# A two-layer encoder on eight cores: the first layer norm's vectors as one row that TensorE spreads into PSUM, the first loads in another order, one low half moved to GpSimd

## The chip, the cores and the metric

The kernel runs on one Trainium2 chip, on 8 cores as one program. Cores 0 to 3 work on the prompt sequence and cores 4 to 7 on the sample sequence. Each core has five engines with an instruction queue of its own: PE (TensorE), DVE (VectorE), ACT (ScalarE), POOL (GpSimd) and SP (SyncE, which here only issues transfers), and 16 DMA engines that move data from HBM. Semaphores order the queues against each other. The metric is the device time of the slowest core in microseconds (us), as the median of several runs.

## The reference

All matrices are float32. What is computed, cut down:

```python
x = layer_norm(x, ln0_g, ln0_b)                 # x: 256 tokens x 1024
for i in range(2):                              # DEPTH = 2
    h = x @ w_in[i]                             # -> qa, ka, va, qb, kb, vb
    oa = global_axial_attention(qa, ka, va, q_norm[i], k_norm[i], ang2d)
    ob = window_sink_attention(qb, kb, vb, sink[i], ang1d)
    o = concat([rms_norm(oa, out_norm_a[i]), rms_norm(ob, out_norm_b[i])])
    x = layer_norm(ALPHA * x + o @ w_out[i], ln1_g[i], ln1_b[i])
    g, v = split(x @ w_up[i])                   # 2 x 2816
    ffn = (gelu(conv3(g, conv_w[i]) + conv_b[i]) * v) @ w_down[i]
    gate = sigmoid(x @ w_ple_gate[i] + b_ple_gate[i])
    x = layer_norm(ALPHA * x + ffn + gate * (p[i] @ w_ple[i]), ln2_g[i], ln2_b[i])

def layer_norm(x, g, b):
    mu = mean(x); var = mean((x - mu) ** 2)
    return (x - mu) * rsqrt(var + 1e-5) * g + b
```

The change is at the very first line, `layer_norm(x, ln0_g, ln0_b)`, and in what is loaded around it.

## The kernel before

Each core computes layer 0 for all 256 tokens of its sequence (two tiles of 128, `t` = 0 and 1), and layer 1's keys and values for all tokens but the rest of layer 1 for its own 64 tokens alone. The weights come as a stream of slots of 128 x 1024 float32 (512 KB), in one fixed order: of layer 0 first `kv` (keys and values, 4 slots, numbers 0 to 3), `qa` (slots 4 to 7), `qb` (8 to 11), then the output projection (from slot 12), and so on.

In layer 0 a product is made of three passes with parts of float32: ACT rounds a slot to its high half (`w_hi`, L877), POOL (L863) or DVE (L1211, where `lo_on_vector` says so) subtracts it from the slot and gets the low half (`w_lo`), and PE adds high x high, low x high and high x low (L1504 to L1506). A step `("split", 0, s)` of the plan stands for the two halves of slot `s`. The activations are treated alike: PE turns a normed tile (L1559, the step `xt`), ACT makes `xt_hi` (L892) and DVE `xt_lo` (L1233).

One list, `PLAN`, gives the order of all steps; each engine walks it and runs what is its own, so each queue is in order. SP issues the transfers in its own order: first x tile 0, the two vectors of the first norm, slot 0, x tile 1, slots 1 to 4, then tables (`rope_sb`, `masks`, `cols`, `sel`, `place_sb`, `gains`, `p_in`), then slot 5 and onward. Five landing places (`raw`, RAW = 5) are reused: slot `s` is issued once the low half of slot `s` - 5 is made. Ahead of slot 12 SP also issues the three vectors of the next norm. The split halves have six places (RING = 6): ACT makes the high half of slot `s` only after PE has used slot `s` - 6.

The first norm (steps `ln0_stats` and `ln0`) runs on DVE tile by tile: statistics (L1064 to L1068), a power on POOL (L827), then two passes over two half rows each: (x - mean) x gain into PSUM (L1073) and x rstd + bias back into `x` (L1078). Gain and bias stand in SBUF in `ln_g` and `ln_b`, each loaded as one HBM row of 4 KB that is spread to all 128 partitions by the transfer itself (L752, L753: 512 KB written for each). `WARM` counts small products of the identity that PE runs where it has nothing to do (L1544): 24 ahead of the first `xt` and 10 behind it; each float32 product is two MATMUL instructions in the trace.

## Time and profile before

| what | value |
|---|---|
| median of 3 runs | 520.9 us (519.47 to 522.04) |
| the profiled execution, its own time | 520.28 us |
| its span, on the slowest core (4) | 518.5 us |
| spans of the other cores | 512.8 to 516.5 us |
| PE busy on core 4 | 473.9 us (91%) |
| DVE, ACT, POOL busy | 248.5, 213.1, 235.7 us |
| mean granted TensorE clock, cores | 0.967 to 0.975 |
| chain that ended last: PE, DMA, DVE, ACT, POOL | 75%, 7%, 7%, 5%, 2% |

The span runs from the first to the last instruction of a core; the profiled execution's own time is 1.8 us more than its longest span. A share of the chain says which engine held up the end, and not how busy it was: DMA is 7% of that chain though its engines work through most of the span. The times that follow are microseconds from the start of the core's span.

### The profile page before, as it was taken

How to read it: one execution, taken by the hardware profiler on the slowest of the kernel's cores; microseconds unless marked ns; L12 is line 12 of the kernel's file. 1: busy time of each engine (PE TensorE's matmuls, PEld its weight loads, DVE VectorE, ACT ScalarE, POOL GpSimd, SP SyncE). 2: the span in 40 equal slices, each digit the busy share in tenths (PEclk: the TensorE clock that was granted, in tenths of full speed). 3: DMA queues.
4: the chain of work that ended last, by engine and by line, in shares of the span. 5: the costliest groups of instructions: out<-in, count | busy, mean ns of one | idle time of the engine just before them, and what ended most of it. 6: DMA issues, size and time to landing. Idle time of an engine off the chain costs nothing.

```text
span 518.5 us, 8637 instructions; the slowest of 8 cores (512.8 to 518.5 us)
## 1 busy us (share of the span) xinstructions
PE 473.9 (91%) x3345; PEld 374.3 (72%) x3345; DVE 248.5 (48%) x522; ACT 213.1 (41%) x411; POOL 235.7 (45%) x144
## 2 busy tenths in 40 slices
PE   5799757899999999999999999999968999998893
PEld 5688545678789999999999888878437445455662
DVE  3875887655848546643344521158355141031303
ACT  1454478554446536555555534321146110041300
POOL 1848549527699948796773534542103100000000
PEclk9799998799999999999999999999986999999998
DMA  8969503122646785565556466588999469999990
GB/s 228 291 219 269 154 0 124 40 81 85 201 142 182 231 286 182 194 214 171 184 188 197 157 207 201 190 282 239 302 335 342 163 243 270 281 357 338 329 336 22
DMA packets 31589, 109.63 MB, mean 211 GB/s; under 512 B 3693, under 2 KB 4925, under 8 KB 31549
## 3 DMA queue, kind: packets, MB, share of 16 engines
q1 hardware_dynamic: 31549, 109.08, 66.0%
q8 instruction: 27, 0.44, 0.4%
q14 instruction: 13, 0.11, 0.1%
HBM read 108.80 MB, written 0.26 MB: 210 GB/s over the span
## 4 chain that ended last, share of the span: by engine, by line
PE 75%; DMA 7%; DVE 7%; ACT 5%; POOL 2%; issue 2%; DVEq 1%; SPq 0%; ACTq 0%
PE ps L1504 16%; PE ps L1506 16%; PE ps L1505 16%; PE ps L1539 7%; DMA raw<-in_weights_dram 7%; PE ps L1534 5%; PE ps L1809 5%; POOL w_lo L863 2%; PE ps L1656 1%; ACT probs L956 1%; PE ps L1684 1%; PE ps L1632 1%; ACT w_hi L877 1%; PE ps L1804 1%; PE ps L1582 1%
## 5 line engine op out<-in xcount | busy, mean ns | idle before, releaser
L863 POOL TENSOR_TENSOR w_lo<-raw,w_hi 128x1024 fp32r<-128x1024 f32 x78 | 191.6, 2474 | 77.8 <-ACT w_hi L877 77.2
L877 ACT ACTIVATE w_hi<-raw 128x1024 fp32r<-128x1024 f32 x100 | 105.0, 1056 | 93.8 <-PE ps L1506 65.1
L1506 PE MATMUL ps<-xt_hi,w_lo 128*128 128x256 f32 x352 | 99.6, 283 | 0.0
L1504 PE MATMUL ps<-xt_hi,w_hi 128*128 128x256 f32 x352 | 99.6, 283 | 0.0
L1505 PE MATMUL ps<-xt_lo,w_hi 128*128 128x256 f32 x352 | 99.6, 283 | 0.0
L1504 PEld LDWEIGHTS ps<-xt_hi,w_hi 128*128 128x128 f32 x352 | 67.6, 192 | 0.0
L1505 PEld LDWEIGHTS ps<-xt_lo,w_hi 128*128 128x128 f32 x352 | 67.6, 192 | 0.0
L1506 PEld LDWEIGHTS ps<-xt_hi,w_lo 128*128 128x128 f32 x352 | 67.6, 192 | 0.0
L1211 DVE TENSOR_TENSOR w_lo<-raw,w_hi 128x1024 fp32r<-128x1024 f32 x22 | 34.5, 1569 | 50.1 <-ACT w_hi L877 50.1
L827 POOL TENSOR_TENSOR ln_r<-ln_r,half_neg 128x1 f32<-128x1 f32 (+1 forms) x8 | 4.4, 554 | 109.8 <-DVE ln_r L1195 90.8
L1504 PE MATMUL ps<-w_hi,xt_hi 128*128 128x512 f32 x96 | 38.6, 403 | 1.8 <-issue 1.0
L857 POOL TENSOR_TENSOR probs<-probs,den 128x512 f32<-128x512 f32 (+1 forms) x25 | 22.0, 887 | 39.8 <-DVE den L1300 39.8
L1397 DVE SCALAR_TENSOR_TENSOR h_new<-ps,cols,h_new 128x255 f32<-128x255 f32 x44 | 21.2, 481 | 35.9 <-ACT h_new L1030 34.3
L1506 PE MATMUL ps<-w_hi,xt_lo 128*128 128x512 f32 x96 | 37.7, 393 | 0.0
L1505 PE MATMUL ps<-w_lo,xt_hi 128*128 128x512 f32 x96 | 37.7, 392 | 0.0
L1506 PE MATMUL ps<-w_hi,h_lo 128*128 128x512 f32 x88 | 34.9, 397 | 0.0
L1504 PE MATMUL ps<-w_hi,h_hi 128*128 128x512 f32 x88 | 34.9, 396 | 0.0
L1505 PE MATMUL ps<-w_lo,h_hi 128*128 128x512 f32 x88 | 34.9, 396 | 0.0
L1045 ACT ACTIVATE h_new<-h_new 128x256 f32<-128x256 f32 (+1 forms) x28 | 11.6, 414 | 42.7 <-DVE h_new L1397 33.6
L1406 DVE SCALAR_TENSOR_TENSOR h_new<-ps,cols,h_new 128x64 f32<-128x64 f32 x44 | 9.5, 277 | 33.6 <-ACT h_new L1038 33.2
L1504 PEld LDWEIGHTS ps<-w_hi,xt_hi 128*128 128x128 f32 x96 | 18.3, 191 | 6.3 <-issue 1.2
L1656 PE MATMUL ps<-ident,probs 128*128 128x128 f32 x82 | 15.4, 308 | 6.1 <-POOL probs L857 6.1
(231 smaller groups left out, 824.6 us busy)
## 6 DMA issues: line engine op xcount, KB each, us to landing
raw<-in_weights_dram SPq DMA_DIRECT2D x118, 512.0 KB, 4.6
raw_w<-in_weights_dram SPq DMA_DIRECT2D x36, 512.0 KB, 18.2
raw_h<-in_weights_dram SPq DMA_DIRECT2D x15, 512.0 KB, 14.6
raw_xt<-in_weights_dram SPq DMA_DIRECT2D x12, 512.0 KB, 18.7
raw_x<-in_weights_dram SPq DMA_DIRECT2D x6, 512.0 KB, 18.3
raw_p<-in_weights_dram SPq DMA_DIRECT2D x5, 512.0 KB, 7.7
ln_g<-in_vectors_dram SPq DMA_DIRECT2D x4, 512.0 KB, 8.1
ln_b<-in_vectors_dram SPq DMA_DIRECT2D x4, 512.0 KB, 9.8
```

Source lines behind the costliest of these rows:

```text
L857: pool.tensor_tensor(blocks, blocks, den_of(l, g).unsqueeze(2).to_broadcast([P, q, SEQ]), ALU.mult).then_inc(p_norm.sem, 1)
L863: pool.tensor_tensor(w_lo[:, RING_AT[s], :], landing_place(s), w_hi[:, RING_AT[s], :].bitcast(F32), ALU.subtract).then_inc(lo_pool.sem, 1)
L877: act.activation(w_hi[:, RING_AT[s], :], landing_place(s), ACT.Copy).then_inc(w_hi_done.sem, 1)
L1211: dve.tensor_tensor(w_lo[:, RING_AT[s], :], landing_place(s), w_hi[:, RING_AT[s], :].bitcast(F32), ALU.subtract).then_inc(lo_dve.sem, 1)
L1397: ins = dve.scalar_tensor_tensor(out=dst, in0=src, scalar=conv_w(l, 2 * a, j), in1=dst, op0=ALU.mult, op1=ALU.add)
L1504: pe.matmul(out, a[0], b[0], start=first, stop=False, skip_group_check=loose)
L1505: pe.matmul(out, a[0], b[1], start=False, stop=False, skip_group_check=loose)
L1506: return pe.matmul(out, a[1], b[0], start=False, stop=last, skip_group_check=loose)
L1534: ins = pe.matmul(ps[0:R, bank, :], left[:, first + i, :], w[:, i, :], start=starts and i == 0, stop=stops and i == 1)
L1539: return [pe.matmul(ps[n * OWN:(n + 1) * OWN, bank, at], left, pair[n], start=first, stop=last) for n in range(2)]
L1656: ins = pe.transpose(ps[:, bank, at:at + P], probs[:, g % 4, i * 256 + kb * P:i * 256 + (kb + 1) * P], ident[:, :])
L1809: ins = pe.matmul(ps[32 * c:32 * c + 32, bank, 0:width], xot[:, k, at:at + 32], w[:, ki, c * width:(c + 1) * width], start=first, stop=last)
```

## The change

The first norm's gain and bias are loaded as two rows on one partition (8 KB in all) and PE spreads them over 128 partitions into PSUM: four products of a row of ones with a 512-wide piece of the rows, into banks 6, 7 (gain) and 2, 3 (bias). DVE reads them from there, and writes the centred rows into `x` in place of PSUM. The new step `("vectors", 0)` stands first in the plan. Slot 0, x tile 1, slots 1 to 4 and what the rotary tables need (`rope_sb`, layer 0's `gains`) are issued in another order; the other tables come behind slot 4. `lo_on_vector` loses its entry for `kv`, so that the low half of slot 1 is made by POOL and not by DVE. The statistics of tile 1 (`ln0_stats`, 0, 1) stand one step later in the plan, and the small products of PE are fewer. The wait for the tables and the copy into `place_sb` move from DVE's work behind `xt` to the first score maximum.

```diff
-WARM = (24, 10, 5)
+WARM = (2, 4, 5, 4)
@@ lo_on_vector
-        return {"kv": i == 1, "qa": i in (1, 3), "down": i % 2 == 1, ...
+        return {"qa": i in (1, 3), "down": i % 2 == 1, ...
@@ plan
-    steps = [("ln0_stats", 0, 0), ("ln0", 0, 0)] + [("split", 0, s) for s in range(RING - 1)]
+    steps = [("vectors", 0), ("ln0_stats", 0, 0), ("ln0", 0, 0)] + [("split", 0, s) for s in range(RING - 1)]
...
-    at = steps.index(("split", 0, 1))
+    at = steps.index(("split", 0, 1)) + 1
@@ SP
-            for t in range(TT):
-                sp.dma_start(x[:, t, :], x_seq[t * P:(t + 1) * P, :]).then_inc(x_landed[t], 16)
-                if t == 0:
-                    load_norm(0, first_norm_landed)
-                    load(0)
-            for s in range(1, RAW):
-                load(s)
-            for dst, src in ((rope_sb, rope), (masks, mask), (cols, columns), (sel, select)):
...
+            sp.dma_start(x[:, 0, :], x_seq[0:P, :]).then_inc(x_landed[0], 16)
+            sp.dma_start(first_rows[:, :, :], vectors[0:2].unsqueeze(0)).then_inc(first_norm_landed, 16)
+            load(0)
+            sp.dma_start(x[:, 1, :], x_seq[P:2 * P, :]).then_inc(x_landed[1], 16)
+            load(1)
+            load(2)
+            sp.dma_start(rope_sb[:, :, :, :], rope).then_inc(rope_landed, 16)
+            load(3)
+            sp.dma_start(gains[:, 0, :], bcast(rows[0])).then_inc(rope_landed, 16)
+            load(4)
+            for dst, src in ((masks, mask), (cols, columns), (sel, select)):
...
@@ DVE, the step ln0
-                    centred = ps[:, 2:4, :].rearrange("p a n -> p (a n)")
-                    dve.wait_ge(first_norm_landed, 32)
-                    norm_apply(x[:, t, :], centred, x[:, t, :], ("ln0_stats", l, t)).then_inc(ln_done.sem, 1)
+                    gain, bias = (ps[:, first:first + 2, :].rearrange("p a n -> p (a n)") for first in (HEAD, SCORE))
+                    dve.wait_ge(vectors_made, 1)
+                    norm_apply(x[:, t, :], x[:, t, :], x[:, t, :], ("ln0_stats", l, t), gain, bias).then_inc(ln_done.sem, 1)
@@ PE
+                if kind == "vectors":
+                    pe.wait_ge(first_norm_landed, 16)
+                    for i, bank in enumerate(BANKS[step]):
+                        ins = pe.matmul(ps[:, bank, :], ones_row[:, :], first_rows[:, i // 2, i % 2 * 512:(i % 2 + 1) * 512], start=True, stop=True)
+                    ins.then_inc(vectors_made, 1)
+                    keep_warm(WARM[3], 0)
```

On SP, from its first transfer to the first slot that waits for a landing place, there stood before:

```order
L756 DMA x<-in_x_seq_dram 128x1024
L752 DMA ln_g<-in_vectors_dram 128x1024
L753 DMA ln_b<-in_vectors_dram 128x1024
L745 DMA raw<-in_weights_dram 128x1024
L756 DMA x<-in_x_seq_dram 128x1024
L745 DMA raw<-in_weights_dram 128x1024 x4
L763 DMA rope_sb<-in_rope_dram 128x768
L763 DMA masks<-in_mask_dram 128x768
```

and now:

```order
L762 DMA x<-in_x_seq_dram 128x1024
L763 DMA first_rows<-in_vectors_dram 1x2048
L752 DMA raw<-in_weights_dram 128x1024
L765 DMA x<-in_x_seq_dram 128x1024
L752 DMA raw<-in_weights_dram 128x1024 x2
L768 DMA rope_sb<-in_rope_dram 128x768
L752 DMA raw<-in_weights_dram 128x1024
L770 DMA gains<-in_rows_dram 128x136
L752 DMA raw<-in_weights_dram 128x1024
L773 DMA masks<-in_mask_dram 128x768
```

The two transfers of 512 KB each behind x tile 0 are gone and one of 8 KB stands there; `rope_sb` and one `gains` moved ahead of slots 3 and 4.

On DVE, from the first norm's second pass on tile 0 to the same pass on tile 1, there stood before:

```order
L1078 SCALAR_TENSOR_TENSOR x<-ps,ln_r,ln_b 128x512 x2
L1064 BN_STATS bn<-x 128x6 x2
L1066 BN_AGGR mv<-bn 128x2
L1068 TENSOR_SCALAR ln_r<-mv 128x1
L1211 TENSOR_TENSOR w_lo<-raw,w_hi 128x1024
L1233 TENSOR_TENSOR xt_lo<-ps,xt_hi 128x4x128 x2
L1073 SCALAR_TENSOR_TENSOR ps<-x,mv,ln_g 128x512 x2
```

and now:

```order
L1090 SCALAR_TENSOR_TENSOR x<-x,ln_r,ps 128x512 x2
L1074 BN_STATS bn<-x 128x6 x2
L1076 BN_AGGR mv<-bn 128x2
L1078 TENSOR_SCALAR ln_r<-mv 128x1
L1245 TENSOR_TENSOR xt_lo<-ps,xt_hi 128x4x128 x2
L1085 SCALAR_TENSOR_TENSOR x<-x,mv,ps 128x512 x2
L1090 SCALAR_TENSOR_TENSOR x<-x,ln_r,ps 128x512 x2
```

The low half of slot 1 left this place (it stands on POOL now, behind that of slot 0), and each pass of the norm has one operand in PSUM and one in SBUF where the first one had two in SBUF.

On PE, from its first instruction to the first product of layer 0's keys and values, the queue now reads:

```order
L1560 MATMUL ps<-ident 128x128 x2
L1573 MATMUL ps<-first_rows,ones_row 128x512 x4
L1560 MATMUL ps<-ident 128x128 x4
L1582 MATMUL ps<-ident,x 128x128 x8
L1560 MATMUL ps<-ident 128x128 x4
```

Before, 24 of the small products stood ahead of the eight transposes and 10 behind them, and nothing else.

## Rows read from the trace of the kernel before

**Rows 1.** Chain of waits, core 4, 0 to 60 us: start, duration, what.

```profile
15.41 15.19 DMA raw<-in_weights_dram
...
30.62 1.07 ACT w_hi L877
...
40.08 10.64 DMA raw<-in_weights_dram
...
51.70 0.59 ACT k_split L924
...
56.38 0.63 PE ps L1612 x4
```

**Rows 2.** Chain of waits, core 0, 14 to 56 us.

```profile
17.75 5.25 DVE ps L1073 x2
...
23.96 1.47 PE ps L1559 x8
25.44 0.43 PE ps L1504
...
28.38 0.23 PE ps L1505
...
33.72 1.07 ACT w_hi L877
...
37.91 9.40 DMA raw<-in_weights_dram
```

**Rows 3.** Timeline of DVE, core 4: start, duration, instruction, idle time before and its releaser.

```profile
4.14 1.29 DVE L1064 BATCH_NORM_STATS2 bn<-x 128x6 f32<-128x512 f32 x2 [4.14 <-DMA x<-in_x_seq_dram]
...
10.46 1.42 DVE L1073 SCALAR_TENSOR_TENSOR ps<-x,mv,ln_g 128x512 f32<-128x512 f32 x2 [4.52 <-DMA ln_b<-in_vectors_dram]
11.96 1.41 DVE L1078 SCALAR_TENSOR_TENSOR x<-ps,ln_r,ln_b 128x512 f32<-128x512 f32 x2
...
15.47 1.23 DVE L1211 TENSOR_TENSOR w_lo<-raw,w_hi 128x1024 fp32r<-128x1024 f32 x1 [0.40 <-ACT w_hi L877]
...
17.81 5.33 DVE L1073 SCALAR_TENSOR_TENSOR ps<-x,mv,ln_g 128x512 f32<-128x512 f32 x2
23.22 1.41 DVE L1078 SCALAR_TENSOR_TENSOR x<-ps,ln_r,ln_b 128x512 f32<-128x512 f32 x2
```

**Rows 4.** DMA rate, core 4, 3 to 15 us, in 40 slices of 0.3 us.

```profile
GB/s 287 355 109 55 14 41 41 191 191 218 0 0 0 246 82 259 150 137 205 410 396 423 396 410 423 437 410 423 437 396 423 423 423 396 423 369 396 396 314 369
```

**Rows 5.** Transfers issued at 1 to 3 us, core 4: KB, us from issue to landing.

```profile
ln_g<-in_vectors_dram SPq DMA_DIRECT2D x1, 512.0 KB, 7.9
```

**Rows 6.** Timeline of PE, core 4.

```profile
3.31 7.22 PE L1544 MATMUL ps<-ident 128*128 128x128 f32 x48 [3.31 <-POOLq L821]
...
17.70 0.48 PE L1504 MATMUL ps<-w_hi,xt_hi 128*128 128x512 f32 x1
...
24.12 1.94 PE L1559 MATMUL ps<-ident,x 128*128 128x128 f32 x8 [3.44 <-DVE x L1078]
25.71 0.78 PE L1504 MATMUL ps<-w_hi,xt_hi 128*128 128x512 f32 x1
```

**Rows 7.** Stretches, core 4, line L1544 alone: PE busy (count), weight loads, granted clock.

```profile
3.30:6.50 3.20, 3.19 (x15) 3.19 (x16) 1.00 1.17 114
7.00:10.50 3.50, 3.50 (x32) 3.34 (x30) 1.00 1.00 300
```

**Rows 8.** Stretch, core 4: busy PE, PEld, DVE, ACT, POOL, granted clock, DMA.

```profile
13.00:16.00 3.00, 3.00 (x17) 2.76 (x15) 2.45 (x6) 1.61 (x3) 2.88 (x2) 0.59 1.06 359
```

**Rows 9.** Timeline of PE, core 4: float32 products 512 wide, layer 1.

```profile
365.94 7.03 PE L1534 MATMUL ps<-raw_p,xot 128*66 128x512 f32 x16
```

**Rows 10.** Timeline of DVE, core 4, 200 to 212 us.

```profile
203.06 0.42 DVE L1416 TENSOR_TENSOR h_new<-h_new,ps 128x256 f32<-128x256 f32 x1 [0.55 <-ACT h_new L1045]
203.40 2.50 DVE L1428 TENSOR_TENSOR h_lo<-h_new,h_hi 128x256 fp32r<-128x256 f32 x1
```

**Rows 11.** Timeline of POOL, core 4, 200 to 212 us.

```profile
198.29 14.79 POOL L863 TENSOR_TENSOR w_lo<-raw,w_hi 128x1024 fp32r<-128x1024 f32 x6
```

More of the change, by code:

```diff
@@ L359, in banks_of @@
         kind, l = step[:2]
-        if kind == "win" and step[4] == 0:
+        if kind == "vectors":
+            banks[step] = (HEAD, HEAD + 1, SCORE, SCORE + 1)
+        elif kind == "win" and step[4] == 0:
             banks[step] = (win_bank(*step[1:4]),)
@@ L477, in encoder @@
         h_own = sb("h_own", [P, FT, OWN])
+        with nc.sbuf_tensor("first_rows", [1, 2, D], F32) as first_rows:
+            pass
         ple = sb("ple", [P, TT, D])
@@ L526, in encoder @@
         first_norm_landed = landing("first_norm_landed")
+        rope_landed = landing("rope_landed")
         fixed_landed = landing("fixed_landed")
@@ L550, in encoder @@
         ln_done = signal("ln_done", "ln0", "ln1", "ln2")
+        vectors_made = landing("vectors_made")
         turned_half = signal("turned_half", "xt", "xt1")
@@ L753, in load_norm @@
                 sp.dma_start(ln_b[:, :], bcast(vectors[first + 1])).then_inc(sem, 16)
-            for t in range(TT):
-                sp.dma_start(x[:, t, :], x_seq[t * P:(t + 1) * P, :]).then_inc(x_landed[t], 16)
-                if t == 0:
-                    load_norm(0, first_norm_landed)
-                    load(0)
-            for s in range(1, RAW):
-                load(s)
-            for dst, src in ((rope_sb, rope), (masks, mask), (cols, columns), (sel, select)):
-                sp.dma_start(dst[:, :, :] if dst is not rope_sb else dst[:, :, :, :], src).then_inc(fixed_landed, 16)
+            sp.dma_start(x[:, 0, :], x_seq[0:P, :]).then_inc(x_landed[0], 16)
[9 more added lines that the diff above has]
+            for dst, src in ((masks, mask), (cols, columns), (sel, select)):
+                sp.dma_start(dst[:, :, :], src).then_inc(fixed_landed, 16)
             sp.dma_start(place_sb[0:R, 0:R], place).then_inc(fixed_landed, 16)
-            for l in range(DEPTH):
-                sp.dma_start(gains[:, l, :], bcast(rows[l])).then_inc(fixed_landed, 16)
+            sp.dma_start(gains[:, 1, :], bcast(rows[1])).then_inc(fixed_landed, 16)
             sp.dma_start(p_in[:, :, :], p_seq.rearrange("(t p) n -> p t n", p=P)).then_inc(p_landed[0], 16)
@@ L1068, in norm, with norm_apply @@
                 return dve.tensor_scalar(ln_r[0:n, :], mv[0:n, 1:2], eps, None, ALU.add)
-            def norm_apply(src, centred, out, step):
+            def norm_apply(src, centred, out, step, gain=None, bias=None):
                 n = src.shape[0]
+                if gain is None:
+                    gain, bias = ln_g[0:n, :], ln_b[0:n, :]
                 for b in range(2):
                     dve.scalar_tensor_tensor(out=half_row(centred, b), in0=half_row(src, b), scalar=mv[0:n, 0:1],
-                                             in1=half_row(ln_g[0:n, :], b), op0=ALU.subtract, op1=ALU.mult)
+                                             in1=half_row(gain, b), op0=ALU.subtract, op1=ALU.mult)
                 dve.drain()
@@ L1276, in _ @@
                     n = ROWS[l]
+                    if (l, g) == (0, 0):
+                        dve.wait_ge(fixed_landed, 16 * 5)
+                        dve.tensor_copy(place_sb[0:R, R:R + 1], place_sb[0:R, 0:1])
                     if g == 0:
@@ L1457, in freed @@
                     return [xt_split.after(step)] + ([xt_hi_done.after(step)] if kind == "own" else [])
+                if kind == "vectors":
+                    return [ln_done.after(("ln0", 0, 1))]
                 if kind == "own_rows":
@@ L1552, in _ @@
                 lasts = bool(last_slots[step])
-                if kind == "xt" or (kind == "xt1" and l == 0):
+                if kind == "vectors":
+                    pe.wait_ge(first_norm_landed, 16)
[3 more added lines that the diff above has]
+                    keep_warm(WARM[3], 0)
+                elif kind == "xt" or (kind == "xt1" and l == 0):
                     t = step[2]
```

9 lines of the change are left out of this document (5 added, 4 removed).

## The prediction

> **What bounds the kernel now.** I read the page's chain first. PE holds 75% of it and is busy for 91% of the span, but nearly all of DMA's 7%, and most of what DVE, ACT and POOL hold, lies at the start. So the change works on the one stage in which PE is not the bound, and the question is how many microseconds of the first 56 it takes away and whether they stay away. Then I read the chain of the first 60 us on two cores, since they are held up by different things.
>
> On core 4, the slowest, the chain is one of loads [rows 1]. Slot 5 is issued at 15.41 and takes 15.19 us to land, since all that was issued before it is served first; only then ACT makes its high half, POOL comes to slots 6 and 8, and that frees the place for slot 13, issued at 40.08. ACT runs in order and stands at slot 13's split until 50.7, so the keys' split (51.70), the second rotation on DVE and the transposes of that rotation on PE (56.38) all come late. On core 0 [rows 2] the chain goes through DVE's first norm on tile 1 (5.25 us), PE's transposes (23.96) and PE's products up to the ACT split at 33.72, which waits until PE has used slot 2. Behind that the chain is the same: a load issued at 37.91 that takes 9.40. A gain must therefore come out of both: the products must start earlier, and slot 5 must land earlier.
>
> Next the queues of that stage. DVE waits until 10.46 for `ln_b`, though x was there at 4.14 [rows 3]. The two vectors are slow to load: the rate is high while x lands, then for 17 slices of 0.3 us (3.6 to 8.7) it averages some 114 GB/s, and from there on it is near 410 [rows 4]. On tile 1 the first pass of the norm takes 5.33 us where tile 0's took 1.42 [rows 3]; the difference lies under POOL's low halves. PE makes 12 products from 17.70 to 20.68, stands idle for 3.44 us waiting for that norm, and takes up its products again at 25.71 [rows 6].
>
> **The vectors.** The 8 KB of rows stand in the queue behind x, whose landing ends DVE's wait at 4.14 [rows 3]; a landing together with x is the lower end. The upper end is the landing of `ln_g`, issued at the same place: 1.19 + 7.9 = 9.1 [rows 5]. I take 4.4, since 8 KB are a sixty-fourth of x's load. Then PE makes four float32 products 512 wide, which are eight MATMUL instructions as the small ones are two each (48 for 24) [rows 6]. One such instruction took 7.03 / 16 = 0.43 us [rows 9], at the full clock. PE starts slow: in its first 3.2 us it began 15 small ones, later 32 in 3.5 us [rows 7], so at first one takes twice as long, whatever the clock column says there. Bounds for eight: 3.4 us (all at the higher of the two levels, 2.4 GHz) and 6.9 (all at 1.2). I take 5.2, half of them at either level, since PE has run for only about a microsecond by then. The spread vectors are ready at 9.6 (bounds 7.5 and 16). DVE's wait of before ended at 10.46: **0.9 us** gained. Behind DVE's new wait stand both tiles' norms; behind PE's, everything.
>
> The Trainium skill (DMA: Bandwidth & Descriptors, Rules for kernel authors) speaks against a load of this shape: an outermost dimension of fewer than 16 leaves the whole transfer to at most that many of the 16 engines. By it these two rows would go through two engines, 4 KB each; no row here shows which engines took a transfer. At the 32 KB per engine that x needs, that is an eighth of x's transfer time for those two, and the sum would not move by more than 0.2 us.
>
> **Tile 0.** From 10.46 to the first product at 17.70 were 7.24 us. Out of that come the low half of slot 1 (1.23 us) and the 0.40 us that DVE waited for its high half [rows 3]. The rest stays: two passes, tile 1's statistics, one `xt_lo`. So 5.6 us from the vectors to the first product: 15.2, **2.5 us** earlier in all. The passes themselves I leave at their 0.71 us a half row: `x<-ps,ln_r,ln_b` has the same mix, one operand in PSUM and one in SBUF [rows 3]. Their upper bound, 2.7 us, is the pass with both operands in SBUF under POOL. I take the lower, because the row most like the new ones, `h_new<-h_new,ps`, took 0.42 us for 256 columns while POOL ran low halves without a pause, and beside it the one with two SBUF operands took 2.50 [rows 10, 11].
>
> **Tile 1.** That same contention goes away: the first pass falls from 5.33 to 1.42 us, **3.9 us** less on DVE. From its start (17.81) to the transposes (24.12) were 6.3 us, so 2.4 are left; it starts about 0.1 us behind the first product, at 15.3, and half a tile is ready at 17.7. PE comes later than that: its 12 products took 3.0 us at the higher clock, and would take 12 x 0.43 = 5.2 at the lower [rows 2, 6]. With PE's work now in pieces I expect it to start them at the lower level, as it fell to 0.59 on the mean of 13 to 16 us after the small products ended [rows 8]; I take 4.1, so PE ends at 19.3, the transposes start at once (no idle time left), and with 1.3 us for them the products go on at 20.6 against 25.71: **5.1 us** earlier. Those of before then ran their first ones at the lower level (0.43 each on core 0, later 0.23) [rows 2], which cost about 1 us. New ones follow a PE that was not idle; half of that is **0.5 us** more. PE's path: 5.6 us.
>
> **The loads.** 1 MB of vectors leaves the queue ahead of all weights. It took from x's landing to `ln_b`'s, 4.14 to 10.46, so slot 5 should land **6.3 us** earlier, at 24.3. The lower bound is its bytes at the later rate, 1.05 MB / 0.41 = 2.5 us, if the slow 5.1 us are not the vectors' own fault. I take the upper end, because x ahead of them ran at 287 and 355 [rows 4]. What was moved behind slot 4 (masks, `p_in` and the others) keeps its place ahead of slot 5, so it adds nothing; it is first needed by PE and DVE behind 46 us. SP issues as many transfers as before, and slot 5 is no longer held at 15.41 by slot 0's low half, which is made by about 9.5.
>
> **Costed at nothing.** POOL's extra low half, some 2.4 us (14.79 / 6) [rows 11]: with slot 0 landed near 6 (x's 4.14, 0.5 MB at 0.41 MB per us, and some), POOL can run five of them back to back and end slot 3's at about 20 and slot 4's at 22.5; PE needs slot 3 at about 22, and were POOL 2 us later, PE would wait and show it. The 24 fewer small products lie in PE's idle time. The copy into `place_sb` lies in DVE's wait for the first scores.
>
> **The sum.** At 56 us the later of the two paths counts: 5.6 us on PE's, up to 6.3 on core 4's loads. So 5.6 us. From there on the chain goes over attention and products that are bound by engines, and every later load waits for an engine, so it moves as a whole. 520.28 - 5.6 = 514.7 us for the profiled execution; the median shown is 0.6 higher, so 515.3.
>
> **Rivals.**
> *The start of the loads is slow whoever comes first.* If 3.6 to 8.7 us are a slow start of eight cores at once and not the vectors', slot 5 gains 2.5 us and core 4 with it: 520.9 - 2.5 = 518.4. For it: on core 4 the loads alone decide. Against it: x went through at 287 to 355 GB/s just before.
> *The clock stays at its lower level.* If PE's pieces keep it there until slot 0 is used for tile 1, the other half of the first 12 products (1.1 us) and 18 more at 0.43 for 0.23 (3.6 us) are lost: 520.9 - 5.6 + 4.7 = 520.0. Against it: with work without a pause from 25.4 core 0 was back at 0.23 by 28.4 [rows 2].
> *The rows come late.* The slower side: if the small load lands no sooner than `ln_b` did (10.4), and all eight instructions run at the lower level (6.9), DVE begins at 17.3. PE's second start stands 20.6 - 9.6 = 11 us behind that, at 28.3 against 25.71: 2.6 us late, 523.5. It decides from 14.7 on. Against it: the queue holds nothing but x ahead of it.
> *The gain is given back.* The loads ahead of the second rotation (slots 10 to 13 beside three more vectors, 9.4 us and more from issue to landing) [rows 2] find a busier queue and the stage ends only 2 us earlier: about 519.
>
> **How the numbers follow.** The forecast with 4 to 7.5 us of gain has 0.66, the slow start 0.15, the clock 0.06, a gain given back 0.06, late rows 0.07. Half a per cent is 2.6 us, about what a measurement of this kernel can tell from no change. Faster by more: 0.66, and over half of the slow start's 0.15 (its 2.5 us is the edge, and more if the other cores' slack counts), 0.74. Within it: the rest of that and two rivals, 0.19. Slower: 0.07. The range runs from 512.5 (vectors as early as 7.5, and PE's whole clock loss gone, with the medians' own spread) to 519.0, which takes in the slow start and leaves out the others. Predicted: 515.3.
>
> **What would show it.** Vectors ready near 9.6, by DVE's first pass; both tiles' passes near 1.4 us for two halves; the first product near 15.2; no idle PE ahead of the second transposes; slot 5's high half on core 4 at 24 to 25; the rotation's transposes (56.38) near 50.8; everything behind that as long as before. I am wrong if DVE starts after 12, if the passes take over 2 us, if slot 5 lands after 27, or if the stretch behind the attention's start grows.

## The result and the profile after

| what | before | changed |
|---|---|---|
| median of the runs | 521.14 us (519.47 to 522.08) | 525.59 us (523.94 to 529.56) |
| ratio | | 1.0113, interval 1.0081 to 1.0146 |
| profiled execution, its own time | 520.28 us | 525.67 us |
| its span, on the slowest core | 518.5 us (core 4) | 523.7 us (core 3) |
| PE busy on that core | 473.9 us | 488.8 us |

The ratio, here and below, leaves out runs in which one half of the chip came out clearly slower than the other, so it need not be the quotient of the medians.

Predicted were 515.3 us, with a range up to 519.0. The changed kernel is slower, and the prediction was wrong. The spans of the profiled execution show at once that the cores no longer agree. Each row is one core, its span and its mean granted TensorE clock:

```profile
core 0: 514.1 us, clock 0.973
core 1: 512.4 us, clock 0.975
core 2: 519.4 us, clock 0.925
core 3: 523.7 us, clock 0.922
core 4: 512.9 us, clock 0.978
core 5: 514.4 us, clock 0.973
core 6: 519.7 us, clock 0.926
core 7: 522.1 us, clock 0.925
```

Four cores end at 512 to 514 us, and core 4, which took 518.5 us before, is 5.6 us faster. That is the number of the predicted sum, but not by its path, as is seen below; cores 0, 1 and 5, whose clock stayed up too, changed by -0.2, -3.8 and +0.6 us. The other four, two pairs of neighbours, are 5 to 11 us longer than these at a clock near 0.92. All 12 runs of the changed kernel on record had one to three such pairs, not always the same ones, and so its slowest core was always one of them. The ten runs of before beside them took 519.5 to 522.1 us; of their cores only those of the profiled execution are on record, all at 0.967 or more. In other rounds some runs of before had such pairs (told below with each).

Where the clock was lost is seen in stretches of time, first on core 3 and then on core 4 (columns: stretch, length, busy PE, PEld, DVE, ACT, POOL with counts, granted clock, DMA share, GB/s):

```profile
19.00:22.00 3.00, 3.00 (x19) 2.55 (x18) 1.40 (x2) 1.18 (x2) 3.00 (x2) 1.00 1.00 293
23.00:26.00 3.00, 3.00 (x13) 2.51 (x12) 2.95 (x7) 0.75 (x1) 1.85 (x1) 0.81 1.02 417
100.00:120.00 20.00, 20.00 (x95) 14.81 (x94) 9.91 (x21) 8.83 (x17) 6.34 (x7) 0.81 0.16 53
190.00:200.00 10.00, 10.00 (x86) 10.00 (x85) 4.23 (x9) 5.63 (x10) 5.85 (x3) 1.00 0.80 289
```

```profile
23.00:26.00 3.00, 3.00 (x14) 2.49 (x14) 3.00 (x5) 1.42 (x3) 2.23 (x1) 1.00 0.66 249
100.00:120.00 20.00, 20.00 (x102) 15.32 (x101) 10.79 (x17) 7.96 (x16) 8.87 (x8) 1.00 0.27 81
```

On core 3 the clock falls from 1.00 to 0.81 between 22 and 25 us, about five behind the first product, and is back at 1.00 behind some 184 us, with PE as busy as ever. Core 4 does the same work at 1.00 throughout. What that costs is read from one step that all cores make: PE's transposes of the next norm's second tile, and those behind the feed-forward. On PE of core 3 and of core 4 of the changed kernel, then on core 4 of before:

```profile
140.75 1.22 PE L1582 MATMUL ps<-ident,x 128*128 128x128 f32 x8
355.27 1.04 PE L1582 MATMUL ps<-ident,x 128*128 128x128 f32 x8
```

```profile
133.06 1.06 PE L1582 MATMUL ps<-ident,x 128*128 128x128 f32 x8
342.87 1.03 PE L1582 MATMUL ps<-ident,x 128*128 128x128 f32 x8
```

```profile
137.52 1.06 PE L1559 MATMUL ps<-ident,x 128*128 128x128 f32 x8
```

Core 3 is 7.7 us behind core 4 at this step and 12.4 us at the next. Core 4 comes there 4.5 us earlier than before, but most of that is not the stage's: at its first score product it was 1.3 us ahead (58.55 for 59.82). In between, the clock of core 4 had fallen in the kernel before (0.93, 0.50 and 0.72 in the three stretches of 4 us from 92 to 104 us), and now it stayed at 1.00; an estimate from these three figures is 4 x (0.07 + 0.50 + 0.28) = 3.4 us at the full clock. Why it fell there is not shown.

Now the stage that was changed. PE of core 3, from the vectors to the second tile (in brackets idle time before and its releaser; answers to [rows 6]):

```profile
4.59 7.19 PE L1573 MATMUL ps<-first_rows,ones_row 1*128 1x512 f32 x8
...
14.10 1.97 PE L1582 MATMUL ps<-ident,x 128*128 128x128 f32 x8 [0.32 <-DVE x L1090]
15.86 1.75 PE L1560 MATMUL ps<-ident 128*128 128x128 f32 x8
17.37 0.48 PE L1520 MATMUL ps<-w_hi,xt_hi 128*128 128x512 f32 x1
...
20.22 1.03 PE L1582 MATMUL ps<-ident,x 128*128 128x128 f32 x8
21.01 0.47 PE L1520 MATMUL ps<-w_hi,xt_hi 128*128 128x512 f32 x1
```

The eight instructions of the vectors took 7.2 us, so the first product stands at 17.37 and not at 15.2. But its 12 products take 2.85 us, PE waits for nothing behind them, and tile 1's products start at 21.01 (on core 4 at 21.41, where they started at 25.71). DVE of core 4 (answers to [rows 3]; the last row lies in the second rotation):

```profile
12.36 1.41 DVE L1085 SCALAR_TENSOR_TENSOR x<-x,mv,ps 128x512 f32<-128x512 f32 x2 [5.89 <-PE ps L1573]
...
18.07 1.40 DVE L1085 SCALAR_TENSOR_TENSOR x<-x,mv,ps 128x512 f32<-128x512 f32 x2
...
49.26 2.21 DVE L1153 TENSOR_SCALAR rq<-rq 128x8 f32<-128x8 f32 x1
```

The pass on tile 1 takes 1.40 us where it took 5.33. The chain of core 4 (answers to [rows 1]) and PE's row at its end:

```profile
1.19 3.90 DMA first_rows<-in_vectors_dram
...
35.21 10.84 DMA raw<-in_weights_dram
...
47.03 0.59 ACT k_split L934
```

```profile
53.75 1.09 PE L1635 MATMUL ps<-ident,rot 128*128 128x128 f32 x4 [5.23 <-DVE rot L1186]
```

Slot 13 is issued 4.9 us earlier than before (40.08), but takes as long to land. DVE then loses 2.0 us of that again in `rq`, which took 0.17 us there before. PE has done its products by 48.5 and stands idle for 5.23 us; the four transposes come at 53.75 and not at 50.8, and the products behind them start at the lower of the two levels (0.43 us each).

### The profile page after: what moved, and what is told of

Read it like the earlier page. It is cut to its first block, busy times and chain, and to the rows that moved or that the text cites. A ratio compares the mean times of both kernels' runs of the same rounds, so it can differ in the third digit from the quotient of the medians.

```text
span 523.7 us, 8557 instructions; the slowest of 8 cores (512.4 to 523.7 us)
## 1 busy us (share of the span) xinstructions
PE 488.8 (93%) x3305; PEld 383.6 (73%) x3305; DVE 232.0 (44%) x521; ACT 213.2 (41%) x411; POOL 235.8 (45%) x146
## 4 chain that ended last, share of the span: by engine, by line
PE 75%; DVE 8%; DMA 5%; ACT 5%; POOL 2%; issue 2%; DVEq 2%; SPq 1%; ACTq 0%
PE ps L1520 17%; PE ps L1521 16%; PE ps L1522 16%; PE ps L1555 7%; PE ps L1550 5%; DMA raw<-in_weights_dram 5%; PE ps L1832 5%; POOL w_lo L873 2%; PE ps L1707 1%; PE ps L1679 1%; ACT probs L966 1%; DVE h_new L1420 1%; ACT h_new L1048 1%; PE ps L1582 1%; PE ps L1827 1%
## 5 line engine op out<-in xcount | busy, mean ns | idle before, releaser
L1520 PEld LDWEIGHTS ps<-xt_hi,w_hi 128*128 128x128 f32 x352 | 68.9, 196 | 0.0
L1521 PEld LDWEIGHTS ps<-xt_lo,w_hi 128*128 128x128 f32 x352 | 68.9, 196 | 0.0
L1522 PEld LDWEIGHTS ps<-xt_hi,w_lo 128*128 128x128 f32 x352 | 68.9, 196 | 0.0
L1223 DVE TENSOR_TENSOR w_lo<-raw,w_hi 128x1024 fp32r<-128x1024 f32 x21 | 29.6, 1408 | 51.1 <-ACT w_hi L887 51.0
L1520 PE MATMUL ps<-w_hi,xt_hi 128*128 128x512 f32 x96 | 42.1, 439 | 1.7 <-issue 1.0
L1521 PE MATMUL ps<-w_lo,xt_hi 128*128 128x512 f32 x96 | 41.2, 429 | 0.0
L1522 PE MATMUL ps<-w_hi,xt_lo 128*128 128x512 f32 x96 | 41.1, 428 | 0.0
L1055 ACT ACTIVATE h_new<-h_new 128x256 f32<-128x256 f32 (+1 forms) x28 | 11.6, 413 | 39.4 <-DVE h_new L1411 30.0
L1520 PEld LDWEIGHTS ps<-w_hi,xt_hi 128*128 128x128 f32 x96 | 20.5, 214 | 6.6 <-issue 1.2
L1522 PEld LDWEIGHTS ps<-w_hi,xt_lo 128*128 128x128 f32 x96 | 20.6, 214 | 4.4
```

Source lines behind the costliest of these rows:

```text
L1223: dve.tensor_tensor(w_lo[:, RING_AT[s], :], landing_place(s), w_hi[:, RING_AT[s], :].bitcast(F32), ALU.subtract).then_inc(lo_dve.sem, 1)
L1520: pe.matmul(out, a[0], b[0], start=first, stop=False, skip_group_check=loose)
L1521: pe.matmul(out, a[0], b[1], start=False, stop=False, skip_group_check=loose)
L1522: return pe.matmul(out, a[1], b[0], start=False, stop=last, skip_group_check=loose)
```

## The experiments

Medians of rounds on different chips are not compared with each other, only each with the runs of the kernel before on its own chip. "Pairs" are neighbouring cores at a mean clock under 0.945; this takes in a few runs of 564 to 575 us, of the kernel before too, with four or more cores at 0.80 to 0.84 on the mean. Where a ratio is given, its interval stands behind it.

The theories at first were three: (A) PE's unbroken products behind 17 us bring the 0.81; (B) the earlier loads and low halves beside them do; (C) the fewer small products ahead of them do.

### A pause of PE between the tiles

```diff
+                    if step == ("xt", 0, 1):
+                        pe.wait_ge(*lo_done(4))
```

> The changed kernel, with one more wait on PE: ahead of tile 1's transposes it waits for the low half of slot 4, so that it stands idle for some 3 to 5 us (from about 20 to 24) as it did in the kernel before. Theory A (PE that goes through the products of the first stage without a pause is what brings the granted clock of a pair of cores to 0.81 for about 160 us): no core below 0.96 on the mean, spans of 511 to 516, time 0.985 to 0.995 of before, since the pause lies inside the 5.2 us that PE waits for the second rotation anyway. Theory B (the earlier loads beside the products do it) and theory C (the fewer small products ahead, so that PE starts from the lower level): pairs of cores at 0.92 to 0.93 again, 1.005 to 1.015.

Measured: 533.16 us, with pairs in 4 of 4 runs; on the profiled execution all eight cores. Core 4, in stretches:

```profile
20.00:22.00 2.00, 1.04 (x5) 0.53 (x3) 1.30 (x2) 0.45 (x1) 2.00 (x2) 1.00 0.89 337
22.00:24.00 2.00, 0.00 (x0) 0.00 (x0) 0.00 (x0) 0.00 (x0) 2.00 (x2) 0.81 0.82 219
```

The clock falls to 0.81 while PE stands idle. What sets it off has happened by then; that PE works on without a pause is not needed, and theory A falls as it was put.

### The kernel before, with that pause filled by products

```diff
+                    if step == ("xt", 0, 1):
+                        for _ in range(15):
+                            pe.matmul(ps[:, TURN, :], xt_hi[:, 0, 0:P], w_hi[:, 0, 0:512], start=True, stop=True)
```

> The kernel before, with PE's idle time ahead of tile 1's transposes filled by 15 products of real data (high half of slot 0 with tile 0's turned rows, 0.23 us each) that nobody reads. Loads, vectors, small products and the order of all else are those of before. Theory A: pairs of cores fall to 0.92 to 0.93 on the mean, as in the changed kernel, and the time goes to 1.005 to 1.02 of before. Theories B and C: no core below 0.96, 0.995 to 1.003.

Measured: 531.84, 542.89, 575.07 and 522.07 us; three of four runs had cores at 0.92 or less (in the one of 575.07 us four of them near 0.81 throughout), where none of 13 runs of before beside them had. So the fall needs no edit to the loads: more products in place of the pause can bring it, as theory A expected of this run. On the profiled execution core 4 fell behind 22 us (0.85 in the first row) and core 7 did not (second row):

```profile
22.00:24.00 2.00, 2.00 (x11) 1.63 (x10) 0.00 (x0) 0.00 (x0) 2.00 (x2) 0.85 0.96 316
```

```profile
22.00:24.00 2.00, 2.00 (x11) 1.65 (x10) 2.00 (x2) 0.15 (x1) 2.00 (x1) 1.00 0.59 77
```

### The bytes of the old vectors put back into the queue

Two transfers of 512 KB into `ln_g` and `ln_b`, which nothing waits for, stand ahead of slot 0 again.

```diff
+            load_norm(0, dead_landed)
             load(0)
...
+                    sp.wait_ge(dead_landed, 32)     # ahead of slot 12
```

> The changed kernel with the two transfers of 512 KB that it dropped put back behind the 8 KB, into places that nobody reads, so that slots 0 to 5 land as late as before (slot 0 near 11.9, slot 5 near 30). Theory B: the clock stays above 0.96 and the time is that of before within 0.5%. Theory A: PE still goes without its old pause if slots 2 and 3 are in time; pairs at 0.92 to 0.93 and 1.01 to 1.02; where slots 2 and 3 come late there is a pause again and it may be cured with them, so that only a run with the drop speaks clearly. Theory C: 1.01 to 1.02.

Measured: pairs in 5 of 10 runs; the five others took 520.1 to 522.7 us (ratio 0.9965, 0.9941 to 0.9988). With later loads the fall comes in half of the runs and not in all of them. Theory B has a part, and not the whole.

### Slot 1's low half on DVE again

```diff
-        return {"qa": i in (1, 3), ...
+        return {"kv": i == 1, "qa": i in (1, 3), ...
```

> The changed kernel with the low half of slot 1 on DVE again, as before. All theories: the clock of pairs drops as in the changed kernel. On undisturbed cores the low half is 1.2 us ahead of the first product on DVE if slot 1 lands in time, so the first product comes up to 1.2 us later than 17.4 and the rest of the stage moves by 0 to 1 us; time within 0.3% of the changed kernel's (1.008 to 1.015 of before).

Measured: 529.69 us, ratio 1.0131 (1.0067 to 1.0196), pairs in 6 of 6 runs. So the fall doesn't need this part of the change.

From here on a fourth theory (D): the 0.81 follows when the first products run at the higher level of the clock from the start, on all cores at about the same time. The trace of the kernel before speaks against it in part: in its profiled execution six of the eight cores made all 12 products of tile 0 at 0.23 us apart (cores 2 and 7 did not), with starts from 16.88 to 18.58 us, and no core fell; in the changed kernel all eight did, from 17.06 to 18.07 us.

### No small products behind the vectors and the transposes

```diff
-WARM = (2, 4, 5, 4)
+WARM = (2, 0, 5, 0)
```

> The changed kernel without the small products behind the vectors and behind tile 0's transposes (only two stay at the start). PE then idles between the vectors and the transposes and again ahead of the first product, so it should start its products of tile 0 at the lower of its two levels (0.43 us each, as the kernel before does on some cores), and reach the higher one some 3 us later, as in the kernel before. Theory D (the granted clock of 0.81 follows when PE goes straight from its start at the lower level into products at the higher level on all the cores at once): no pair of cores at 0.81 behind 22 us, or in under a third of the runs; the products of tile 0 take 2 us longer and the time is 518 to 521. Theory B (the earlier loads and splits are what brings it): pairs at 0.81 in every run as in the changed kernel, 525 to 529. Theory C (too few small products ahead bring it): the same or worse, 526 to 533.

Measured: 517.87 us, ratio 0.9897 (0.9855 to 0.9938), pairs in 1 of 4 runs (of before in 3 of 19 beside them). PE of core 4:

```profile
17.08 0.79 PE L1520 MATMUL ps<-w_hi,xt_hi 128*128 128x512 f32 x1 [0.99 <-DVE xt_lo L1245]
17.67 0.63 PE L1521 MATMUL ps<-w_lo,xt_hi 128*128 128x512 f32 x1
18.10 0.63 PE L1522 MATMUL ps<-w_hi,xt_lo 128*128 128x512 f32 x1
```

The products of tile 0 follow each other at 0.43 us, the lower level, for all but the last two, and it takes them to nearly 22 us; that is 2 us lost, and the kernel is 1% faster than the one before. What fills PE's idle time, costed at nothing, decides the sign.

### The weights behind slot 4 held back

```diff
             for s in LOADS[RAW:]:
+                if s == LOADS[RAW]:
+                    sp.wait_ge(*lo_done(4))
```

> The changed kernel with slot 5 and all later loads held on SP until slot 4's low half is made (near 23 us), so that no weights are moved from about 17 to 23 us, while PE works as in the changed kernel. Slot 5 lands some 3 to 6 us later than in the changed kernel, which by itself costs 0 to 4 us. Theory B (the loads beside the first products bring the 0.81): no core at 0.81, all at 0.967 or more over the span, 516 to 520. Theory D (PE's first products at the higher level on all cores at once bring it): pairs at 0.81 from 22 to 25 us as before in most runs, 525 to 530.

Measured: pairs in 5 of 11 runs, in the six others 519.4 to 521.8 us. As with the old bytes, fewer loads beside the first products leave the fall in half of the runs.

### The first product late

```diff
                         keep_warm(WARM[1], 0)
+                        pe.wait_ge(*lo_done(4))
```

> The changed kernel with PE held ahead of the first product of tile 0 until slot 4's low half is made: the first product comes near 23 us and not at 17.4, at the lower level, everything before it stays (loads, splits, vectors, transposes). PE is idle from about 17 to 23 us. Theory D (PE's first products at the higher level bring the 0.81): it comes some 5 us behind the products' rise to the higher level, so not before 30 us, or not at all. Theory B (loads and splits): 0.81 from 22 to 25 us as in the changed kernel, PE idle or not. The delay itself costs up to 5.6 us of PE's start, so that without the 0.81 the time is 517 to 521, with it 527 to 534.

Measured: 523.11 us, ratio 1.0022 (0.9998 to 1.0047), pairs in 1 of 10 runs. Loads and low halves go on as in the changed kernel, and no core of the profiled execution comes to 0.81. So theory B alone can't be it: with the products of tile 0 held back to 24.7 us and started at the lower level, the loads and low halves bring no more pairs than before has (3 of 19).

### Many small products ahead of the vectors

```diff
-WARM = (2, 4, 5, 4)
+WARM = (24, 4, 5, 4)
```

> The changed kernel with 24 small products ahead of the vectors, as the kernel before has ahead of its transposes: they end near 10.5 us with the clock at the higher level, then the eight instructions for the vectors run. If a row of ones against a 512-wide piece takes what other float32 products take, they need 8 x 0.43 = 3.4 us at the higher level and end near 14; if such products with one row of contraction let the clock fall, they need more, up to 7, and end near 16. The products of tile 0 start 2 to 4 us later than in the changed kernel. On the 0.81: theory C (too few small products ahead) has it gone, 518 to 522; theories B and D have it in some runs still, as the loads are as early and PE's products run at the higher level, 524 to 531.

Measured: 530.85 us, ratio 1.0139 (1.0095 to 1.0184), pairs in 4 of 4 runs, so theory C falls. PE of core 4, and one stretch of it:

```profile
3.44 7.63 PE L1560 MATMUL ps<-ident 128*128 128x128 f32 x48 [3.44 <-POOLq L831]
11.00 3.76 PE L1573 MATMUL ps<-first_rows,ones_row 1*128 1x512 f32 x8
...
17.08 1.97 PE L1582 MATMUL ps<-ident,x 128*128 128x128 f32 x8 [0.32 <-DVE x L1090]
...
20.41 0.77 PE L1520 MATMUL ps<-w_hi,xt_hi 128*128 128x512 f32 x1
20.98 0.56 PE L1521 MATMUL ps<-w_lo,xt_hi 128*128 128x512 f32 x1
21.38 0.39 PE L1522 MATMUL ps<-w_hi,xt_lo 128*128 128x512 f32 x1
```

```profile
28.00:30.00 2.00, 2.00 (x9) 1.69 (x8) 1.85 (x7) 0.97 (x2) 0.00 (x0) 0.81 0.57 217
```

Two things are read here. With the clock up ahead of them the eight instructions of the vectors take 3.76 us and not 7.19, so that term is a matter of the level alone. But right behind them the clock is down again (0.63 from 14 to 16 us and 0.50 from there to 20; the eight transposes take 1.97 us, 1.03 at the higher level), with no more than 0.32 us of idle time in between. And the first product comes 3 us later than in the changed kernel, and the 0.81 some 3 to 5 us later.

### One set of small products at a time

```diff
-WARM = (2, 4, 5, 4)
+WARM = (2, 4, 5, 0)     # idle behind the vectors
+WARM = (2, 0, 5, 4)     # idle behind the transposes of tile 0
```

> The changed kernel with only the small products behind the vectors taken out, so that PE idles for 2.3 us between the vectors and the transposes of tile 0; the four behind the transposes stay. Theory D as the run without either set left it (PE that works without idle time and then makes products at the higher level brings 0.81): the idle 2.3 us delay the rise of the clock to some 2 us behind the first product, the 0.81 comes in under half of the runs, 517 to 520 in the others. If it is the idle time just ahead of the first product that counts, pairs at 0.81 in most runs, 525 to 530.

> The changed kernel with only the small products behind the transposes of tile 0 taken out: PE idles for about 1 us right ahead of the first product, and works without idle time from 4.6 to 16. If the idle time just ahead of the first product counts: 0.81 in under half of the runs, 516 to 519 otherwise. If the early part counts (PE at work without idle time from the vectors to the products): pairs at 0.81 in most runs, 524 to 529, with the products of tile 0 at the higher level as in the changed kernel.

Measured, on one chip (before: pairs in 6 of 18 runs): without the first set 526.13 us, ratio 1.0089 (1.005 to 1.0127), pairs in 5 of 5 runs; without the second 518.25 us, ratio 0.991 (0.9878 to 0.9941), pairs in 2 of 6. That points to the 1.0 to 1.25 us without work right ahead of the first product, and not to the 2.3 us earlier, though these are few runs. In the profiled executions the first left tile 0's 12 products at the higher level but for none to two of them on six cores, four on core 0 and six on core 6; the second put 7 to 12 of them at the lower level on four cores and none on the other four.

### The kernel before with more small products

```diff
-WARM = (24, 10, 5)
+WARM = (40, 20, 5)
```

> The kernel before with more small products (40 for 24 ahead of the first transposes, 20 for 10 behind them), so that PE stands idle nowhere from 3.3 us to its 12th product and starts its products at the higher level on all cores; loads, vectors and low halves are as before, and the idle time between tile 0's and tile 1's products stays. Theory D: pairs at 0.81 from some 5 us behind the first products in most runs, 526 to 534. Theory B (the earlier loads are needed for it) and the view that small products are harmless: no pair at 0.81, the time as before or 0.5 to 1 us less, 520 to 522.

Measured: 522.24 us, ratio 0.9998 (0.9979 to 1.0017), pairs in 1 of 10 runs. Core 0 worked without idle time from 3.32 us, and did its 12 products at the higher level:

```profile
3.32 11.65 PE L1544 MATMUL ps<-ident 128*128 128x128 f32 x80 [3.32 <-POOLq L821]
...
20.06 0.48 PE L1504 MATMUL ps<-w_hi,xt_hi 128*128 128x512 f32 x1
20.37 0.40 PE L1505 MATMUL ps<-w_lo,xt_hi 128*128 128x512 f32 x1
...
24.68 1.22 PE L1559 MATMUL ps<-ident,x 128*128 128x128 f32 x8 [1.60 <-DVE x L1078]
```

Theory D expected the fall here in most runs, and it didn't come (the one run is of 569.67 us). So products at the higher level are not enough by themselves either: beside them either the changed kernel's loads and low halves are needed (there they brought it even with a pause behind tile 0) or more products in the pause (the second experiment).

### The next norm's vectors later, and a square of two edits

With the small products out, what held up the stage was slot 13. Ahead of slot 12 SP issues 1.5 MB of vectors for the next norm. They are moved:

```diff
-                if s == AT[0, "outa", 0, 0]:
+                if s == AT[0, "outa", 0, 0] + 4:
```

> The changed kernel without both sets of small products, and with the three vectors of the next norm (1.5 MB) issued ahead of slot 16 instead of slot 12. This tests where the stage's gain went: by the theory that slot 13 lands late because these vectors stand ahead of it (11.3 us from issue to landing where its bytes need little over one), it lands some 3.7 us earlier (1.5 MB at 0.41 MB per us), the transposes of the second rotation come at 50 to 51.5 instead of 53 to 54.5 and PE's idle time ahead of them falls from about 4 to under 2 us: 514.5 to 516.5. Rival: the rotation then waits for PE, or for the power of the roots on POOL behind its low halves, and nothing is gained: 517 to 518.

Measured: 512.02 us (511.21 to 513.07), ratio 0.9802 (0.9781 to 0.9823), pairs in none of 5 runs. On core 4 the second rotation's transposes come 4.3 us earlier than in the changed kernel, with no idle time:

```profile
49.42 0.63 PE L1635 MATMUL ps<-ident,rot 128*128 128x128 f32 x4
```

Two controls, on one chip: the same move in the kernel before, and in the changed kernel with its small products.

> The kernel before with nothing changed but the three vectors of the next norm, issued ahead of slot 16 instead of slot 12. It is the control for the same move in the changed kernel. PE's idle time ahead of the second rotation's transposes in the kernel before is 3.0 us on core 4 and about 1.3 us on most others; if the vectors ahead of slot 13 cause it here too, that is what can be gained: 518 to 520. If the products that end there are themselves late (PE began tile 1 at 25.7), nothing beyond 1.3 us: 519.5 to 521.

> The changed kernel with its small products as they are and only the three vectors of the next norm moved behind slot 15: the fourth corner beside the changed kernel, the one without both sets of small products, and the one with both edits (512.0). If the small products ahead of the products of tile 0 bring the 0.81 by themselves, whatever is loaded behind 30 us, pairs of cores at 0.81 from 22 to 25 us to about 184 us in every run again: 519 to 524, some 5 us less than the changed kernel and some 8 to 10 more than with both edits. If the 0.81 needs the vectors' transfers too, it is gone: 510 to 513, as the products of tile 0 run at the higher level.

Measured: 527.87 us, ratio 1.0002 (0.9958 to 1.0045), for the first: the move gives the kernel before nothing that can be measured there. In its profiled execution PE no longer waits ahead of those transposes, but on most cores of the kernel before that wait was 1.3 us, less than the interval tells apart. The second took 522.11 us (519.55 to 566.54, without a ratio) where before took 526.93. On that chip the clock went otherwise: nine of 13 runs of before had cores under 0.945, and the profiled execution of the second fell to 0.81 on all eight cores between 27 and 29 us, but came back after some 6 us on cores 4 to 7 and 15 on cores 0 to 3. Core 0 there:

```profile
30.00:34.00 4.00, 4.00 (x17) 3.34 (x16) 3.76 (x5) 1.50 (x3) 4.00 (x2) 0.81 0.44 141
34.00:60.00 26.00, 24.56 (x118) 19.88 (x117) 19.70 (x39) 11.09 (x21) 17.75 (x10) 0.94 0.68 212
```

So whether the changed kernel loses may depend on how long a chip stays down (it was not itself run on that one), and the corners had to be set on one chip (before: 524.8 us, pairs in 3 of 18 runs).

> The first corner of a square on one chip: the changed kernel as it is. Chips differ (on the last one all cores came to 0.81 for some 10 us only, and the kernel before took 526.9). If the fall of the clock behind the first products is what makes the changed kernel slow, its ratio to the kernel before on this chip is 1.005 to 1.015 where its cores stay at 0.81 to about 184 us, and 0.985 to 0.99 where they come back soon.

> The second corner: the changed kernel without both sets of small products. Products of tile 0 at the lower level, no fall to 0.81 behind them: ratio 0.987 to 0.993 to the kernel before, on a chip of either kind.

> The third corner: small products as in the changed kernel, the three vectors of the next norm behind slot 15. The fall to 0.81 comes as in the first corner, so against the fourth corner it costs what the first does against the second; the vectors' move is worth 4 to 6 us on cores whose clock does not fall and less on those whose clock does, as PE is then too slow for the loads to be what it waits for: ratio 0.995 to 1.010.

> The fourth corner: no small products and the vectors behind slot 15. Ratio 0.978 to 0.983, as in the run before. If the two edits add up, the gain against the second corner is 4 to 6 us.

| | vectors ahead of slot 12 | ahead of slot 16 |
|---|---|---|
| small products as changed | 528.60 us, 1.0105 (1.0069 to 1.0141), pairs in 6 of 6 | 526.81 us, 1.0052 (1.0012 to 1.0091), pairs in 10 of 10 |
| without the two sets | 519.05 us, 0.9892 (0.9853 to 0.993), pairs in 0 of 7 | 512.72 us, 0.9809 (0.974 to 0.9877), pairs in 0 of 4 |

Taking the two sets out, and with them the fall of the clock, is worth 9.6 us (528.60 - 519.05), and 14.1 with the vectors later; the 2 us that tile 0 loses by it are in these sums. The vectors' place is worth 6.3 us where the clock stays up and 1.8 where it falls. The two don't add up. In the profiled execution of the first corner four of the six cores at 0.81 reach the second rotation's transposes without a wait (the others wait 2.9 and 4.3 us), and in the third corner none waits: there PE is too slow to have to wait for slot 13. The kernel with both edits is 1.9% faster than the one before and 3.0% faster than the changed one (512.72 / 528.60).

## Why the prediction was wrong, step by step

*The step that failed.* "From there on the chain goes over attention and products that are bound by engines, and every later load waits for an engine, so it moves as a whole." It doesn't on cores whose clock falls: from the second rotation to the transposes behind the feed-forward, cores 2, 3, 6 and 7 took 8.0 to 11.6 us longer than in the kernel before, and the four others between 1.8 us less and 1.1 more. The prediction took the granted clock behind the stage as given. It named as a sign of its own error that "the stretch behind the attention's start grows"; it grew.

*The edit that carried it was costed at nothing.* "The 24 fewer small products lie in PE's idle time." They do, and so do the 16 instructions of them that stayed. But those last fill the gap ahead of the first product, so that all eight cores start tile 0's products at the higher level, and with the earlier loads the fall then came in every run (47 of 47, counted below). Without them: 0.9892 instead of 1.0105.

*The size of the stage's gain.* "5.6 us on PE's, up to 6.3 on core 4's loads. So 5.6 us." At the second rotation the eight cores were 0.2 to 3.2 us earlier than before, core 4 by 2.6. So the term was too large as well, and that core 4 ends 5.6 us earlier is luck: the rest came behind the stage, most of it where its clock had fallen in the kernel before and now did not.

*The vectors.* The rows landed at 5.1 on core 4 and by 4.6 on core 3 (4.4 predicted): fine. The Trainium skill (DMA: Bandwidth & Descriptors, Rules for kernel authors) speaks against so short an outermost dimension. In the trace that cost little: on core 4 the rows landed 0.4 us behind x (5.09 for 4.66), 3.90 us from issue to landing. The eight instructions were taken at 5.2 us and took 7.19, 0.3 more than the upper bound, as they ran at the pace of the lower level throughout. So DVE began on the vectors 0.4 to 2.4 us later than before (1.9 on core 4), and not 0.9 earlier.

*Tile 0.* From the vectors to the first product 5.6 us were predicted, 5.3 to 5.6 came. Its start was no earlier than before, by the vectors' miss.

*Tile 1.* The contention went away as predicted (1.40 for 5.33 us); the Trainium skill (SBUF — State Buffer, Who interferes with whom) says of DVE instructions with at most one input in SBUF, outside certain fast modes, that they don't contend with GpSimd, and the trace agrees (on core 4 a low half on POOL began at 18.11, the pass at 18.07). Tile 1's products start at 21.0 to 21.4 (20.6 predicted). Two misses cancel here: the start was 2.2 us late, and the 12 products took 2.85 us, not 4.1, since they ran at the higher level. That second miss helped the sum, and is the very thing that the fall goes with.

*The loads and the end of the stage.* The old vectors were the slow loads, as predicted: slot 5's high half began at 22.80 on core 4 and not at 30.62 (6.3 us taken, 7.8 came), so the rival of a slow start whoever comes first falls. But then the high half of slot 6 waited for PE until 26.05, and slot 13 was issued only 4.9 us earlier. And the second rotation came only 2.6 us earlier on core 4 (53.75, predicted 50.8): slot 13 still took 10.84 us to land behind the next norm's vectors, and DVE's small `rq` took 2.21 us beside POOL's low halves. The rival "the gain is given back" named these three vectors, at 0.06; the run that moved them shows it was right about them.

*What stays open.* By all runs together: with the changed kernel's loads, pairs came in every run of the kernels whose products of tile 0 ran at the higher level for the most part (the changed kernel in both rounds, with a pause, with slot 1 on DVE, with more small products, without the first set, with the vectors later: 47 of 47, the chip left out that comes back soon), and in 2 of 30 of those where at least six of the 12 ran at the lower one on every core (without both sets, the late product, both edits). Without the second set alone, where half of the cores did, it was 2 of 6; in the kernel before, 12 of 68 beside them. The level is read from one profiled execution of each kernel. With the old bytes back the same start gave 5 of 10, with the weights held 5 of 11, and with the kernel before's loads 3 of 4 with the pause filled and 1 of 10 with the pause. That several loads add up to a limit fits this but is not shown.

The Trainium skill (TensorE: Matmul & The Clock Gate, Seeing it yourself) tells of a limiter for peak current that takes a whole die (here cores 0 to 3 or 4 to 7) to 13 of 16 clock pulses, which is the 0.81 of the rows. Otherwise than there, pairs of cores fell here while their neighbours on the die stayed at 1.00, and they came back at some 184 us with PE busy for 10.00 of 10 us; only on the chip that comes back soon did the four cores of a die go together. No run here measured a current, and which part of the loads or low halves adds to it was not separated. Nor was the level of the first products separated from how much work PE has done by then.

## What to carry to other kernels

A core's clock behind a stage can depend on how the stage starts: read spans and granted clock of all cores before believing a sum from one. Small products that keep PE at the higher level are not free; where all cores begin dense work together, going without them cost 2 us of that work here, and the kernel came out 10 us faster. And when a stage is made faster, look for the next transfer ahead of the one it will wait for: moving 1.5 MB that nothing needed yet was worth 6 us, but only once the clock stayed up.

## What the runs showed of the hardware

- The granted clock went to 0.81 on pairs of neighbouring cores, four to eight us behind their first products of tile 0, also with PE idle by then (0.00 of 2 us on core 4 in the run with a pause), and stayed there to 180 to 189 us. On one chip the four cores of a die fell together, ten to twelve us behind, and came back after some 6 and 15 us.
- Products with one row of contraction, 512 wide in float32, did not raise PE's clock: eight took 7.19 us behind small ones, at the pace of the lower level though the column of the granted clock reads 1.00 there. From the higher level they took 3.76 us, and right behind them the clock came down (0.63 from 14 to 16 us).
- A DVE instruction of 128 x 8 with its one input in SBUF took 2.21 us beside POOL's low halves and ended when the last of them did (at 51.47; POOL's four ended at 42.05 + 9.39 = 51.44); beside none it took 0.17 (40.19).
